# Moving one tile's expert choice from ahead of the first sublayer to beside its gate and output projections

## The edit

Tile 1 of run 0 is no longer chosen ahead of the first block. Its four groups are chosen after the ab attention: two before the gate of ab is applied, two before the output of ab is added. Its scratch gets its own place, over operands of the ab attention. No rows are taken by VectorE in the ab gate, the ab output and the c projections any more. Of tile 1's 128 U rows, 96 are taken from the c gate to the head norms of run 1 (before: 50 from the ab gate to the c projections, 78 from the c gate on), and 32 in the attention of run 1, two a unit. Tile 1's gelu moves behind that attention. In it, two of three of the remaining V rows of tile 0 go to TensorE (before: one of three), so a unit has 2 rows on TensorE and 3 on VectorE (before: 1 and 2).

```diff
-ROWS_PER_UNIT = {"ab": 5, "c": 5, 1: 3}
-SUMS_PER_UNIT = {"ab": 2, "c": 2, 1: 1}
+ROWS_PER_UNIT = {"ab": 5, "c": 5, 1: 5}
+SUMS_PER_UNIT = {"ab": 2, "c": 2, 1: 2}
...
-TURN_AT = {"ab": (0, 0), "heads 1": (0, 1)}
+TURN_AT = {"ab": (0, 0), "attention 1": (0, 1)}
...
+        CHOICE, CHOICE_AB = Choice(16384), Choice(3072)
...
-        U1_EARLY = 50
+        U1_EARLY = NSEL - 32
         items(0, "u", 0)
-        items(0, "v", 0, 0, a)
+        items(0, "v", 0, 0, b)
         items(0, "u", 1, 0, U1_EARLY)
-        items(0, "v", 0, a, b)
-        items(0, "u", 1, U1_EARLY)
-        items(0, "v", 0, b)
+        for u in range(16):
+            for kind, t, k in (("v", 0, b + 3 * u), ("u", 1, U1_EARLY + 2 * u), ("v", 0, b + 3 * u + 1),
+                               ("u", 1, U1_EARLY + 2 * u + 1), ("v", 0, b + 3 * u + 2)):
+                items(0, kind, t, k, k + 1)
...
-            return t == 0 and (k % 5 in (1, 3) if k < b else (k - b) % 3 == 1)
+            return t == 0 and (k % 5 in (1, 3) if k < b else (k - b) % 3 < 2)
...
             def turn(place):
                 if place in TURN_AT:
+                    top_exp(*TURN_AT[place])
                     gelu_exp(*TURN_AT[place])
...
-                top_exp(0, 0)
-                top_exp(0, 1)
                 turn("ab")
...
                 if place in TURN_AT:
-                    gelu_first(*TURN_AT[place])
-                    gelu_last(*TURN_AT[place])
+                    weigh(*TURN_AT[place])
...
                 rows_upto(0, "v", 0, [k for k in OWN[0, 0] if k < a][-1])
-                pace("ab")
-                rows_free(0, "u", 1, U1_EARLY - 1)
+                for g in range(2):
+                    choose(0, 1, g)
                 silu_out("ab", ("z_ab",))
+                for g in range(2, GROUPS):
+                    choose(0, 1, g)
+                top_shift(0, 1)
                 turn_to_v("gated ab")
                 add_out(("h_ab",), ("y", "ab"), H["x"])
...
-                pace("c")
                 turn_to_v("c")
...
-                rows_upto(0, "u", 1, U1_EARLY - 1)
-                pace(None)
                 rows_free(0, "v", 0, [k for k in OWN[0, 0] if k < b][-1])
...
                 pace("c")
-                rows_free(0, "u", 1, NSEL - 1)
+                rows_free(0, "u", 1, U1_EARLY - 1)
                 silu_out("c", ("z_c",))
...
                 if r == 1:
+                    rows_upto(0, "u", 1, U1_EARLY - 1)
                     rows_free(0, "v", 0, OWN[0, 0][-1])
...
-            for t in range(T):
-                choose_tile(0, t, norm_ab)
-            for t in range(T):
-                top_scale(0, t)
+            choose_tile(0, 0, norm_ab)
             first_block()
```

More of the change, by code:

```diff
@@ L287, in program, with __init__ @@
         SC = [wk(14336, 2048), wk(8192, 2048)]
[L288 to L291, removed]
+        class Choice:
+            def __init__(self, at):
+                self.tv, self.cand = wk(at, 2 * PEER_HEADS, TOPK), wk(at + 256, 256)
+                self.keyf, self.placef = wk(at + 512, 256), wk(at + 768, 2, NSEL)
+                self.pos_s = wk(at + 1024, 256).bitcast(U32).rearrange("p (a b) -> p a b", a=2)
+                self.key_u, self.pos_u = wk(at + 1280, 256).bitcast(U32), wk(at + 1536, 128).bitcast(U32)
+        CHOICE, CHOICE_AB = Choice(16384), Choice(3072)
         early = ring[:, :, :].rearrange("p n d -> p (n d)")
@@ L1475, in gelu_first @@
                 p, rows_at["pace"] = rows_at["pace"], 0.0
-                rows_upto(r, "u", t, NSEL - 1)
+                if rows_at["next"] <= PLACE[r, "u", t, NSEL - 1]:
+                    rows_upto(r, "u", t, NSEL - 1)
                 v.wait_ge(slot_used, PLACE[r, "u", t, NSEL - 1] + 1)
@@ L1951, in choose @@
                 l, n = RUN[r][0], NSEL // GROUPS
+                c = CHOICE_AB if (r, t) == (0, 1) else CHOICE
+                TV, CAND, keyf, placef, pos_s, key_u, pos_u = c.tv, c.cand, c.keyf, c.placef, c.pos_s, c.key_u, c.pos_u
                 top, at_n, at_k = pick[:, t, :], slice(n * g, n * g + n), slice(2 * n * g, 2 * n * g + 2 * n)
```

## What the kernel has to compute

```python
def peer_ffn(x, w_q, sub_keys, u_emb, v_emb):          # per chunk of 128 tokens:
    q = (xc @ w_q).reshape(128, 8, 2, 128)
    s = einsum('thid,hikd->thik', q, sub_keys)
    s1, i1 = top_k(s[:, :, 0], 16); s2, i2 = top_k(s[:, :, 1], 16)
    cand = s1[..., :, None] + s2[..., None, :]          # 256 candidates of a head
    top_s, pos = top_k(cand, 16); eidx = ...            # 8 heads x 16 = 128 experts of a token
    gate = softmax(top_s)
    hid = gelu(einsum('td,thkd->thk', xc, u_emb[eidx])) # 128 gathered U rows a token
    return einsum('thk,thkd->td', gate * hid, v_emb[eidx])   # 128 gathered V rows a token

x = first_block(x, ...)                                 # sublayers ab and c, then a norm
x = second_block(x, c, ctx, ...)                        # layer 0: context (run 0), x (run 1); layer 1: x (run 2)
```

## Where the time went without the edit

| | us |
|---|---|
| median of 3 runs | 3802.92 (3784.32 to 3807.03) |
| profiled execution, its time | 3802.86 |
| its span in the trace | 3801.1 |
| TensorE busy | 2768.4 (73%) |
| VectorE busy | 2217.1 (58%) |
| GpSimd busy | 1732.5 (46%) |

### One profiled run, no edit

How to read it: one execution, slowest core, us unless ns; L and a number is a source line. 1 busy time by engine, 2 the same in 40 slices (tenths; PEclk the granted TensorE clock), 3 DMA queues, 4 the chain that set the end, 5 groups by cost and what they waited for, 6 DMA issues and landing times.

```text
span 3801.1 us, 31121 instructions
## 1 busy us (share of the span) xinstructions
PE 2768.4 (73%) x10826; PEld 1548.3 (41%) x10826; DVE 2217.1 (58%) x4294; ACT 588.3 (15%) x1409; POOL 1732.5 (46%) x1556
## 2 busy tenths in 40 slices
PE   6899996358788778796339672989899900877289
PEld 3557484224543335646114221434475800322033
DVE  2321279976677988727888447225411598844732
ACT  1310010021411320011102110222300100211021
POOL 0000025466464568404575777740000257577776
PEclk8999997579898899998669996989999955999699
DMA  6654479999898889947798999964144579899999
GB/s 212 240 193 155 159 271 392 399 318 353 294 358 311 289 298 398 372 166 283 245 401 302 372 408 387 399 251 144 67 147 167 179 246 363 308 365 379 368 374 369
DMA packets 402342, 1111.92 MB, mean 293 GB/s; under 512 B 37139, under 2 KB 91603, under 8 KB 401420
## 3 DMA queue, kind: packets, MB, share of 16 engines
q0 software_dynamic: 223024, 811.71, 57.1%
q1 hardware_dynamic: 179164, 298.22, 22.2%
HBM read 1105.52 MB, written 4.29 MB: 292 GB/s over the span
## 4 chain that ended last, share of the span: by engine, by line
PE 50%; DMA 16%; DVE 15%; POOL 10%; issue 6%; ACT 2%; SPq 0%; DVEq 0%; ACTq 0%; POOLq 0%
PE PS L472 30%; PE PS L540 16%; POOL ring L1052 10%; DMA ring<-in_peer_v,eidx 7%; DVE ring L1419 5%; DMA ring<-in_peer_u,eidx 3%; DMA wring<-in_w_mod 2%; DMA wring<-in_w_in 2%; DVE work L1498 1%; DVE acc L1425 1%; ACT work L1067 1%; PE PS L561 1%; DVE work L1504 1%; PE PS L741 1%; DVE work L1914 1%
## 5 line engine op out<-in xcount | busy, mean ns | idle before, releaser
L1052 POOL DMA_INDIRECT ring<-in_peer_u,eidx x768 | 864.7, 1126 | 1517.0 <-DVE work L1910 490.1
L540 PE MATMUL PS<-ring,diag 128*128 128x512 f32 x1984 | 917.5, 610 | 555.7 <-ACT diag L1092 434.5
L1419 DVE SCALAR_TENSOR_TENSOR ring<-ring,xn_peer 128x1024 f32<-128x1024 f32 x768 | 932.3, 1220 | 354.3 <-DMA ring<-in_peer_u,eidx 347.4
L1052 POOL DMA_INDIRECT ring<-in_peer_v,eidx x768 | 857.8, 1117 | 393.0 <-issue 157.3
L540 PEld LDWEIGHTS PS<-ring,diag 128*128 128x128 f32 x1984 | 366.0, 193 | 1082.4 <-ACT diag L1092 632.6
L472 PE MATMUL PS<-wring,xnT 128*128 128x512 f32 (+2 forms) x1728 | 738.1, 589 | 24.7 <-issue 15.6
L1425 DVE SCALAR_TENSOR_TENSOR acc<-ring,small,acc 128x1024 f32<-128x1024 f32 x268 | 343.8, 1283 | 295.7 <-DMA ring<-in_peer_v,eidx 284.9
L472 PE MATMUL PS<-xnT,wring 128*128 128x128 f32 (+1 forms) x2896 | 488.9, 331 | 36.0 <-DMA wring<-in_w_in 22.1
L472 PEld LDWEIGHTS PS<-wring,xnT 128*128 128x128 f32 x1728 | 330.8, 195 | 424.3 <-issue 415.9
L472 PEld LDWEIGHTS PS<-xnT,wring 128*128 128x128 f32 x2896 | 443.2, 196 | 81.0 <-DMA wring<-in_w_in 25.4
L1067 ACT ACTIVATE work<-PS 128x512 f32<-128x512 f32 (+5 forms) x377 | 187.9, 529 | 1073.7 <-PE PS L472 757.5
(11 more groups left out here) (169 smaller groups left out, 1556.3 us busy)
## 6 DMA issues: line engine op xcount, KB each, us to landing
wring<-in_w_in SPq DMA_DIRECT2D x128, 1024.0 KB, 7.3
wring<-in_w_mod SPq DMA_DIRECT2D x48, 1024.0 KB, 14.0
wring<-in_peer_wq SPq DMA_DIRECT2D x24, 1024.0 KB, 6.6
wring<-in_ab_w_in SPq DMA_DIRECT2D x13, 1024.0 KB, 23.1
wring<-in_conv_out_w SPq DMA_DIRECT2D x12, 1024.0 KB, 5.1
wring<-in_w_out SPq DMA_DIRECT2D x12, 1024.0 KB, 8.0
ring<-in_peer_u,eidx POOLq DMA_INDIRECT x768, 6.6
ring<-in_peer_v,eidx POOLq DMA_INDIRECT x768, 6.5
```

The lines of the kernel that those rows point to most:

```text
L540: ins = pe.matmul(PS[:, b + c, :], diag[:, state["summed"] % ND, :], ring[:, m % NG, 512 * c:512 * c + 512], start=(k == SUMS[r, t][0]), s ...
L1052: pool.indirect_dma_start(ring[:, m % NG, :], None, tables[kind], bass.IndirectOffsetOnAxis(ap=eidx[:, r % 2, t, k:k + 1], axis=0))\
L1419: v.scalar_tensor_tensor(out=slot, in0=slot, scalar=1.0, in1=xn_peer[:, t, :], op0=ALU.mult, op1=ALU.mult, accum_out=hid[:, t, k:k + 1]).t ...
```

## Timing with the edit

The kernel now needs 1.4% more time.

| | before | after |
|---|---|---|
| median, us | 3787.01 (10 runs, 3776.84 to 3807.03) | 3844.95 (10 runs, 3818.80 to 3853.54) |
| ratio | | 1.014, 95% interval 1.0113 to 1.0168 |
| profiled execution: time; span | 3802.86; 3801.1 | 3843.06; 3841.2 |

The kernel is slower by 1.4%. The median of before is now that of ten runs; the three first gave 3802.92.

What follows compares the result with a forecast made beforehand. The prediction took VectorE and DMA as both full ahead of the ab attention, and the choice as no longer free after it. Its terms, -10 + 22 - 8 + 13 + 22 + 3 = 42 us, gave 3845 us, 8 in 10 between 3805 and 3880.

Steps and rivals of the forecast that it cites:

- Ahead of the ab attention a gain of about 10 us: Stage ahead of the ab attention: taking one tile's choice off VectorE gains about 10 us, at most 27.
- The claim that DMA fills the stage: Ahead of the ab attention: DMA share 0.98 at 363 GB/s, same bytes moved; 108 MB need 271 us even at 399 GB/s.
- the pressure that the prediction named: Ahead of the ab attention: if VectorE takes rows faster, gathers press on the modulation weights, awaited 14 us at a time.
- The choice behind the ab attention, 22 us: Gate and output after the ab attention: VectorE's 37 us of choice ahead of each of gate and sum; 22 us more.
- No rows in the c projections, -8 us: The c projections lose the U rows between their operations: 8 us less.
- 18 more U rows from the c gate to run 1's attention, 13 us: C gate to head norms: 96 rows instead of 78, at 1.22 us, partly in waits, less the moved gelu: 13 us more.
- Run 1's attention, 22 us: Run 1's attention: VectorE's rows take 59.6 us against 41.1, with 80 gathers instead of 48: 22 us more.
- 3 us lost behind that attention: Behind run 1's attention: tile 1's gelu, moved there, costs 3 us more.
- The other way out, near 3780 us: Whole kernel: stage ahead of ab gains near 27 us, choice hides behind gate and output projections, run 1's extra rows fall into waits.

## Looking back

### Why the prediction was right, and where its steps were off

The forecast, a small loss to 3845 us, came out: 3844.95 us. The expected loss of 42 us was 53 by the ratio (0.014 x 3787) and 58 by the stages of the two traces; that the time fits so well owes 16 us to the kernel before, whose median is 3787 us over ten runs and was 3803 over three.

The main cause of the slower kernel is that the choice of tile 1 left a stage that did not get shorter by it (298.2 and 298.7 us), because DMA is as full there as VectorE was, and went into VectorE's order behind the ab attention, where TensorE has too little work to hide it: that stage takes 91.8 us, and 68.4 us with the choice put back. About three fifths of the loss is the choice's place: with tile 1's choice alone put back ahead of the first block the kernel took 1.0058 of the time before instead of 1.0140. The rest is gathered rows, those for the dot products (U rows) and those that are summed (V rows), which were moved ahead of run 1's attention, into it and, in it, to another engine.

- **Ahead of the ab attention a gain of about 10 us: 0.** The claim that DMA fills the stage was right. VectorE lost 59 us of work and the stage kept its length, with a DMA share of 0.98 in both. The step that failed is the 10 us. The freed VectorE took rows as fast as they came, one in 2.04 us, and tile 0's last U row did end 10 us earlier, at 789 instead of 799 us. But the modulation weights waited 18 to 19 instead of 14 to 17 us a pair, the pressure that the prediction named and put at too little. The modulation ended at 798 instead of 774 us, and tile 0's weights need an exponential that ScalarE runs behind it. With the choice alone put back the modulation ended at 775 us and VectorE's work held the stage, to 801.6 us. With half of tile 0's U rows left out of the changed kernel the stage ended 64.5 us earlier: there it was bytes that set it.
- **The choice behind the ab attention, 22 us: 20.0.** VectorE's program order holds 77 us of choice between the end of the attention and the sum; TensorE has 58 us of work there. The choice was hidden behind the gate and output projections only as far as those last.
- **No rows in the c projections, -8 us: -3.5** (56.1 to 52.6 us, between the start of the transposes and the end of ScalarE's copies). TensorE and ScalarE hold most of that stage's chain; VectorE's rows had under a tenth of it before.
- **18 more U rows from the c gate to run 1's attention, 13 us: 18.5** (198.0 to 216.5 us; 15.3 us of it in the projections and head norms of run 1). The rows taken between VectorE's own operations no longer ran out ahead of the end, and the last twelve were taken in a row in front of the attention.
- **Run 1's attention, 22 us: 29.0, and its reason was a part of the story.** The prediction counted VectorE's rows, 18.5 us more. A unit, one of the attention's 16 steps, took 5.80 us before, all VectorE. With one V row on VectorE and two on TensorE VectorE's unit, U rows included, is 6.90 us; but TensorE's own unit with two V rows is 6.99 us, also with no U row in the attention at all. Undoing either side alone would have kept or raised it: with one V row back on VectorE the unit took 8.1 us. In the changed kernel itself a unit took 7.28 us, and the chain of waits stands mostly on GpSimd's gathers (48.6%, and 16.2% for their landing). But lifting them gives little, since the other two are close behind: without 32 of the 80 gathers, VectorE's work kept, the attention took 122.6 instead of 128.9 us, and with all 80 gathers and the choice back ahead of the first block it took 122.6 us too. The 29 us are thus some 16 us of longer units (14 periods, 1.1 to 1.2 us each), 5 us in the first period, where the rows of the ring are not there yet, about 6 us of gathers, and some 2 us that are not accounted for. Why the kernel with the choice put back was spared the 6 us was not tried.
- **3 us lost behind that attention: 6.6 us came back.** In the chain a wait of 22.7 us for the weights of the convolution's output is gone. Why was not tried. These 6.6 us hide some of what the terms ahead of it missed: up to there the loss was 65 us, where the forecast has 39.

The other way out, near 3780 us, needed a choice that hides wholly behind the gate and output projections: 77 us did not fit beside 58.

### What to carry to other kernels

An engine that is 93% busy in a stage need not be the only one that sets its end. Here the DMA share was 0.98 too, and taking work off the engine only let its gathers press harder on the other transfers. Before work is moved to "beside the projections", add up what the receiving engine already has in program order and compare it with the other engine's length. And where rows go from one engine to another, every engine's unit has to be timed: here VectorE's and TensorE's came out within 0.1 us of each other, and GpSimd's gathers 0.3 us above, so that none alone explained the loss and lightening one bought little.

### What the runs showed of the hardware

A V row added on TensorE costs more than on VectorE in float32: in the kernel with no U row in run 1's attention two rows took 3.60 us of matmuls in eight records, 1.8 us a row at a granted clock of 0.98, against 1.28 us on VectorE. The Trainium skill ("FP8 and Floating Point Precision", TensorE Precision Notes) says that true FP32 makes four passes through the array, and "TensorE: Matmul & The Clock Gate" (Step-by-step: what each phase is for) that one column enters each cycle; an estimate from both, 2 x 4 x 512 columns at 2.4 GHz, is 1.71 us, so the trace agrees within a tenth of a microsecond.

Gathers and weights together ran at up to 409 GB/s in a slice of 96 us, and at 373 GB/s over run 1's attention in the kernel with half of tile 0's U rows. The Trainium skill ("DMA: Bandwidth & Descriptors", Where 436 GB/s comes from) names about 358 GB/s as the limit of transfers between HBM and SBUF; the measurements are above that, and decide. Right ahead of that section the page gives this figure as each core's share when both cores of an HBM domain stream, and higher ones for a core alone; this kernel runs on one core.
